# A state-space layer's output taken row by row through DRAM instead of being turned on TensorE

## The chip, the cores and the metric

One core of a Trainium2 chip runs the whole program. The metric is the device time of one execution in microseconds (us), given as the median of several runs. Engines are called as in the profile: PE is TensorE's matmul, PEld its weight load, DVE VectorE, ACT ScalarE, POOL GpSimd, SP SyncE; SPq and ACTq are the DMA queues that SP and ACT issue to.

## The reference

Two stacks of two layers each run over 512 tokens of width 1024. The first stack is attention of two kinds; the change does not touch it. Each layer of the second stack is a feed-forward block, a token mixer and another feed-forward block. The mixer, cut to what matters:

```python
proj = h @ w_in
u, q, k, v, f, g_a, g_b = jnp.split(proj, cuts, axis=-1)
y_ssm = s5_ssm(u, a_re, a_im, log_dt, b_re, b_im, c_re, c_im, d_skip)
z_val, z_gate = jnp.split(jax.nn.gelu(y_ssm) @ glu_w, 2, axis=-1)
y_a = z_val * jax.nn.sigmoid(z_gate)
attn = forgetting_attention(q, k, v, f + forget_b)          # 8 heads of 64
merged = sigmoid(g_a) * y_a + sigmoid(g_b) * (attn @ attn_w_out)
return merged @ w_out
```

`s5_ssm` has 32 groups of 16 channels with 64 complex states each. For every group it computes, over the 512 tokens, `x[t] = lam_bar * x[t-1] + b_bar @ u[t]` and `y[t] = Re(c @ x[t]) + d * u[t]`.

## The kernel before

**The state-space part.** The 512 tokens are 64 chunks of 8 (`NC`, `CH`). For a group, `U[:, g, :]` holds on 128 partitions 8 time steps by 16 channels, and in its 64 columns the chunks. `Mt[:, g, :]` is a 128x128 matrix that takes the 8 steps of a chunk to the same chunk's 8 outputs. `Xr` and `Zi` hold the state at each chunk's start (64 states of one half of the groups on partitions 0 to 63, of the other half on 64 to 127), and `Cr`, `Ci` take it to the 8 outputs. So a group's output is a sum of three fp32 matmuls in PSUM; an fp32 matmul stands in the trace as two instructions, each with a weight load of its own.

`y_product(i)` (i = 0 to 3) does this for 8 groups and writes PSUM bank 5. It holds `U`, `Xr`, `Zi` stationary (64 columns wide) and streams `Mt`, `Cr`, `Ci` (128 columns); two groups, one of each half, write partitions 0 to 63 and 64 to 127 side by side. The result has chunks on partitions. `take_chunk(i)` on ACT copies it to `Yt`. After the fourth, `turn_y(i)` transposes 8 blocks of `Yt` a time on PE, so that channels come onto partitions, and `keep_y(i)` on ACT copies them to `ych`, in which GELU runs (`gelu` on ACT and DVE, L2275 onward). `zh`, `zl`, GELU's result in two parts, feed the products of the GLU after the loop.

**What stands around it.** All this is laid by hand into the attention's loop over `g` = 0 to 15. Each pass transposes the probabilities of two heads' blocks (`turn_probs`, L2030), computes the scores for the pass two further on (`scores`, L1989 to L1994), does a piece of a gate's projection (`gate_parts`, L158 to L160; three instructions for each of 8 tiles of the contraction) and multiplies by V (`attend`, L2042). `y_product` stands in passes 2 to 5, `turn_y` in 6 to 9, GELU from pass 10. Before the loop `taps` on SP fills `Mt` from `Kn` by 32 small DMAs between the loads of the gates' weights. Each engine works its instructions in the order written; semaphores join them. SP issues the loads of the weight ring (`fetch`, L136, slots freed by POOL's `split_lo`, L152) in the order of use. The PSUM bank of each result is fixed by `hold`: the transposed probabilities `("t", j)` use bank 4 alone for j below 20 and banks 4 and 5 in turn after that; the chunk results `("y", i)` and the turned ones `("yt", i)` use bank 5.

The layer is laid out twice (two layers), so everything here happens twice in an execution.

Of the kernel before, what the change touches and what calls it, by code (L numbers as in the profile page):

```python
# [13 lines left out]
P = 128  # L14
# [202 lines left out]
def first_block(nc, block, mem, consts, own, prev, after, bank, xT, xh, xl, l, w_in, g_q, w_q_up, g_kv, w_kv_up,  # L217
# [1165 lines left out]
    params_in=192, dt_spread=1, tanh_r=1, tanh_x=1, sines=2, r_ready=1, x_ready=1, angle_ready=1, c_rows=64,  # L1383
    c_turned=2, b_powers=2, b_turned=8, c_powers=2, k_taps=2, m_cleared=1, u_out=16, u_in=128, injected=4, states=4,
    chunk_out=4, y_turned=4, gelu_square=4, gelu_arg=4, gelu_tanh=4, skip_added=4, z_split=4, f_split=1,
# [16 lines left out]
def second_block(nc, block, mem, consts, own, prev, after, carried, out, bank, xT, xh, xl, l, mod_b, norm_pre,  # L1402
# [3 lines left out]
    ident, mask, ones, eps, u_dram, g_dram = consts  # L1406
# [76 lines left out]
    Yt = mem("Yt", [P, CH, NG // 2, SG], F32, over="Kn")  # L1483
# [63 lines left out]
    for j in range(2 * YS + 16):  # L1547
        hold(("t", j), 4)
    for i in range(4):
        hold(("y", i), 5)  # L1550
    for i in range(4):
        hold(("yt", i), 5)
    for j in range(NI):
        hold(("s", j), j % 4)
        if j >= 2 * YS + 16:
            hold(("t", j), 4 + j % 2)
# [88 lines left out]
    def _(sp):  # L1645

        def parameters():

            sp.dma_start(prow[0:GP, :].rearrange("g (h p) -> g h p", h=2), a_re[bass.ds(l, 1)].rearrange("a (h g) p -> (a g) h p", h=2)).then_inc(s["params_in"], 16)
            sp.dma_start(prow[GP:2 * GP, :].rearrange("g (h p) -> g h p", h=2), a_im[bass.ds(l, 1)].rearrange("a (h g) p -> (a g) h p", h=2)).then_inc(s["params_in"], 16)  # L1650
            for dst, ap in ((Br, b_re), (Bi, b_im)):
                for h in range(2):
                    sp.dma_start(dst[h * SP_:(h + 1) * SP_, :, :], ap[bass.ds(l, 1), h * GP:(h + 1) * GP].rearrange("a g p n -> p (a g) n")).then_inc(s["params_in"], 16)
            with nc.allow_non_contiguous_dma(reason="eight columns and eight numbers"):
                sp.dma_start(ldt[2 * GP:3 * GP, :], log_dt[bass.ds(l, 1)].rearrange("a (h g) -> (a g) h", h=2)).then_inc(s["params_in"], 16)
                sp.dma_start(fw[:, :, :], mix[:, :, M_F:M_F + HF]).then_inc(s["params_in"], 16)
            for a in range(4):
                own = ssm_d[bass.ds(l, 1)].rearrange("a (h q j m) -> a h q j m", h=2, q=2, j=CH)[:, a // 2, a % 2, :, :]
# [130 lines left out]
    def _(pe):  # L1789
# [176 lines left out]
        for part, label in ((Btr, "xr"), (Bti, "xi")):  # L1966
            for i in range(2):
                out = free(pe, (label, i))
                for g8 in range(8):
                    gp = 8 * i + g8  # L1970
                    for h in range(2):
                        r = slice(h * SP_, (h + 1) * SP_)
                        last = nc.tensor.matmul(out[r, g8 * NC:(g8 + 1) * NC], part[:, gp, r], U[:, GP * h + gp, :], start=True, stop=True)
# [22 lines left out]
        def y_product(i):  # L1996
# [4 lines left out]
            for g4 in range(4):  # L2001
                o = [out[half * NC:(half + 1) * NC, g4 * P:(g4 + 1) * P] for half in range(2)]
                at = [16 * half + 4 * i + g4 for half in range(2)]
                for half, g in enumerate(at):
                    nc.tensor.matmul(o[half], U[:, g, :], Mt[:, g, :], start=True, stop=False)
                for x, to in ((Xr, Cr), (Zi, Ci)):
                    for half in range(2):
                        r = slice(half * SP_, half * SP_ + SP_)
                        last = nc.tensor.matmul(o[half], x[r, 4 * i + g4, :], to[r, 4 * i + g4, 0:8, :].rearrange("p j m -> p (j m)"),  # L2009
                                                start=False, stop=x is Zi)  # L2010
            last.then_inc(s["chunk_out"], 1)

        def turn_y(i):

            out = free(pe, ("yt", i))
            half, first = i // 2, i % 2 * 8
            r = slice(half * NC, (half + 1) * NC)
            wait_read(pe, ("y", 3))
            for j in range(CH):
# [888 lines left out]
```

## Time and profile before

| | |
|---|---|
| median of 3 runs | 3393.69 us (3391.75 to 3395.88) |
| the profiled execution's own time | 3391.75 us |
| span of its profile | 3388.7 us |
| mean granted TensorE clock | 0.977 of full speed |
| PE / PEld busy | 96% / 75% |
| DVE / ACT / POOL busy | 62% / 35% / 40% |
| chain that ended last, by engine | PE 51%, DVE 12%, SPq 2%, DMA 2% |
| DMA, mean over the span | 106 GB/s |

In every view times are microseconds from the start of the span. A row of a timeline gives start, length, engine, source line, operation, what it writes and reads, the tile on PE that it uses (rows*columns), its shape and how many neighbouring instructions are merged in it; a bracket gives the idle time before it and what ended it. PE's instructions are pipelined, so a row's length is more than the distance from one start to the next. The distance between starts is what one costs. Where a window is narrow, only the instructions that run in it are in a row, and that shows single starts.

### The profile page before, as it was taken

The numbers are of one execution on the slowest core, as the hardware profiler recorded it, in microseconds if no ns is written. First come the engines' busy times: TensorE is split into PE (matmuls) and PEld (weight loads), VectorE is DVE, ScalarE is ACT, GpSimd is POOL, SyncE is SP. The second block draws the span as 40 slices with busy tenths as digits, with TensorE's granted clock in tenths as the row PEclk, the third lists the DMA queues.
The fourth block names the chain that finished last, engine by engine and source line by source line (L and its number), as shares of the span: only waits on it lengthen the run. The fifth ranks groups of instructions, "written<-read, shape, count | busy, mean of one in ns | idle before, by whom it ended". The sixth has DMA issues, their size and how long they took to land.

```text
span 3388.7 us, 43762 instructions
## 1 busy us (share of the span) xinstructions
PE 3245.6 (96%) x16074; PEld 2541.7 (75%) x16074; DVE 2087.4 (62%) x2758; ACT 1182.2 (35%) x1808; POOL 1347.1 (40%) x565
## 2 busy tenths in 40 slices
PE   8999999999996999999998999999998999989998
PEld 6666787666785888778677888878887876878887
DVE  3877785777785444898378443464459964774422
ACT  3354423354423222433444222432233335332233
POOL 3302343302342445634143444634454531534454
PEclk9999999999997999999999999999998999999999
DMA  4524482524472332577232332333235771423332
GB/s 135 166 76 125 128 252 75 162 84 126 127 223 73 100 98 80 97 117 98 60 106 81 103 96 81 105 87 98 85 90 86 119 111 32 140 75 99 91 85 72
DMA packets 577891, 359.50 MB, mean 106 GB/s; under 512 B 48898, under 2 KB 528588, under 8 KB 577484
## 3 DMA queue, kind: packets, MB, share of 16 engines
q1 hardware_dynamic: 573908, 351.02, 40.3%
q10 hardware_dynamic: 3832, 6.42, 0.5%
q8 instruction: 101, 1.65, 0.2%
q14 instruction: 50, 0.41, 0.0%
HBM read 344.53 MB, written 10.49 MB: 105 GB/s over the span
## 4 chain that ended last, share of the span: by engine, by line
PE 51%; DVE 12%; SPq 2%; DMA 2%; issue 1%; ACT 1%; POOL 1%; ACTq 0%; POOLq 0%; DVEq 0%
PE bank L158 16%; PE bank L160 16%; PE bank L159 16%; SPq L1725 2%; DVE w_s L2349 2%; DMA w_raw<-in_mix_w_in_dram 1%; DVE xT L2464 1%; DVE z_s L2349 1%; DVE tt_s L2349 1%; DVE ct_s L2349 1%; PE bank L2030 1%; PE bank L2009 1%; POOL w_lo L152 1%; DVE y_s L2452 1%; DVE th_s L2471 0%
## 5 line engine op out<-in xcount | busy, mean ns | idle before, releaser
L152 POOL TENSOR_TENSOR w_lo<-w_raw,w_hi 128x1024 fp32r<-128x1024 f32 (+2 forms) x552 | 1339.1, 2432 | 2004.0 <-ACT w_hi L144 1996.0
L158 PE MATMUL bank<-xh,w_lo 128*128 128x512 f32 x2432 | 974.1, 401 | 46.4 <-DVE xl L2429 26.7
L160 PE MATMUL bank<-xh,w_hi 128*128 128x512 f32 x2432 | 962.3, 396 | 0.0
L159 PE MATMUL bank<-xl,w_hi 128*128 128x512 f32 x2432 | 960.8, 395 | 0.0
L144 ACT ACTIVATE w_hi<-w_raw 128x1024 fp32r<-128x1024 f32 (+2 forms) x552 | 565.9, 1028 | 788.9 <-PE bank L160 683.1
L158 PEld LDWEIGHTS bank<-xh,w_lo 128*128 128x128 f32 x2432 | 461.8, 190 | 167.4 <-issue 46.9
L159 PEld LDWEIGHTS bank<-xl,w_hi 128*128 128x128 f32 x2432 | 462.3, 190 | 104.5 <-issue 4.3
L160 PEld LDWEIGHTS bank<-xh,w_hi 128*128 128x128 f32 x2432 | 461.8, 190 | 99.3
L158 PE MATMUL bank<-HH_s,w_lo 128*128 128x512 f32 x704 | 276.1, 392 | 0.0
L160 PE MATMUL bank<-HH_s,w_hi 128*128 128x512 f32 x704 | 275.7, 392 | 0.0
L159 PE MATMUL bank<-HL_s,w_hi 128*128 128x512 f32 x704 | 275.0, 391 | 0.0
L2584 DVE TENSOR_TENSOR th_s<-th_s,bank 128x512 f32<-128x512 f32 x88 | 60.5, 688 | 321.4 <-PE bank L160 320.4
L2588 DVE SCALAR_TENSOR_TENSOR HL_s<-th_s,HH_s 128x512 f32 x88 | 244.1, 2773 | 10.9
L2160 ACT ACTIVATE th_s<-bank 128x512 f32<-128x512 f32 x88 | 52.6, 598 | 385.2 <-PE bank L160 355.7
L2581 DVE SCALAR_TENSOR_TENSOR th_s<-th_s,bank 128x512 f32<-128x512 f32 x88 | 60.5, 687 | 172.6 <-ACT th_s L2160 172.6
L1126 DVE SCALAR_TENSOR_TENSOR macc_b_l<-m_raw_l,cs_l,macc_b_l 128x512 f32<-128x512 f32 x168 | 160.4, 955 | 4.7
L160 PEld LDWEIGHTS bank<-HH_s,w_hi 128*128 128x128 f32 x704 | 132.2, 188 | 29.3
L159 PEld LDWEIGHTS bank<-HL_s,w_hi 128*128 128x128 f32 x704 | 132.2, 188 | 29.0
L158 PEld LDWEIGHTS bank<-HH_s,w_lo 128*128 128x128 f32 x704 | 132.2, 188 | 28.5
L2401 DVE TENSOR_TENSOR tot_sq_s<-tot_sq_s,sqt_s 128x512 f32<-128x512 f32 x36 | 90.1, 2502 | 95.1 <-ACT sqt_s L2114 94.0
L2390 DVE TENSOR_TENSOR ycr_s<-y_s,xT 128x512 f32<-128x512 f32 x35 | 49.1, 1402 | 114.6 <-ACT y_s L2111 114.4
L718 PEld LDWEIGHTS bank<-tables_sb,PX_l 128*128 128x128 f32 x384 | 47.3, 143 | 48.9 <-DVE PX_l L1184 22.4
(509 smaller groups left out, 4392.1 us busy)
## 6 DMA issues: line engine op xcount, KB each, us to landing
w_raw<-in_ffn_w_in_dram SPq DMA_DIRECT2D x176, 512.0 KB, 3.9
m_raw_l<-in_mod_w_dram SPq DMA_DIRECT2D x128, 512.0 KB, 5.0
w_raw<-in_w_in_dram SPq DMA_DIRECT2D x80, 512.0 KB, 4.0
w_raw<-in_mix_w_in_dram SPq DMA_DIRECT2D x64, 512.0 KB, 9.9
w_raw<-in_ffn_w_out_dram SPq DMA_DIRECT2D x64, 384.0 KB, 3.4
w_raw<-in_ffn_w_out_dram SPq DMA_DIRECT2D x64, 320.0 KB, 3.2
m_half_l<-in_mod_w_dram SPq DMA_DIRECT2D x32, 256.0 KB, 2.7
w_raw<-in_w_out_dram SPq DMA_DIRECT2D x16, 512.0 KB, 4.8
```

The lines of the kernel that those rows point to most:

```text
L144: nc.scalar.activation(ring.hi[s][:, 0:width], ring.raw[s][:, 0:width], ACT.Copy).then_inc(ring.hi_done, 1)
L152: nc.gpsimd.tensor_tensor(ring.lo[s][:, 0:width], ring.raw[s][:, 0:width], ring.hi[s][:, 0:width].bitcast(F32), ALU.subtract).then_inc(rin ...
L158: nc.tensor.matmul(out, wl, xh, start=start, stop=False)
L159: nc.tensor.matmul(out, wh, xl, start=False, stop=False)
L160: return nc.tensor.matmul(out, wh, xh, start=False, stop=stop)
L1126: ins = V.scalar_tensor_tensor(macc[:, :], w, cc, macc[:, :], ALU.mult, ALU.add)
L1725: sp.dma_start(to, Kn[32 * a:32 * a + SG, :, t * SG:P]).then_inc(s["m_in"], 16)
L2349: step.done(dve, V.tensor_tensor(out, a, b, op))
L2401: V.tensor_tensor(tot["sq"][:, :], tot["sq"][:, :], sqt[m % 2][:, :], ADD).then_inc(s["y_added"], 1)
L2581: V.scalar_tensor_tensor(t[:, :], t[:, :], 1.0, bank[2 * v], ADD, MUL).then_inc(evac[2 * v], 1)
L2584: V.tensor_tensor(t[:, :], t[:, :], bank[2 * v + 1], MUL).then_inc(evac[2 * v + 1], 1)
L2588: V.scalar_tensor_tensor(HL[:, to, :], t[:, None, :], 0.5, HH[:, to, :].bitcast(F32), MUL, SUB).then_inc(s["hidden"], 1)
```

## The change

The output of the state-space part is computed with channels on partitions at once: `Mt`, `Cr`, `Ci` are stationary (128 columns), `U`, `Xr`, `Zi` stream (64 columns), one group after the other. ACT copies each bank to `Yc` (128 partitions: 8 steps by 16 channels; 32 groups by 64 chunks). To bring the 8 steps of a channel together, SP writes `Yc` to DRAM in 8 DMAs of 16 partitions and, when they have landed, reads it back into `ych` in one. `turn_y` and `keep_y` are gone. Groups are paired even and odd instead of lower and upper half, which changes the layout of the parameters' loads, of the taps' destination and of some slices. The transposed probabilities take banks 4 and 5 in turn from pass 6 on, and in passes 6 to 9 the scores come after both transposes.

```diff
+    Yc = mem("Yc", [P, NG, NC], F32, over="Kn")
-    for j in range(2 * YS + 16):
+    for j in range(2 * YS + 8):
         hold(("t", j), 4)
     for i in range(4):
         hold(("y", i), 5)
-    for i in range(4):
-        hold(("yt", i), 5)
...
+            sp.dma_start(prow[0:GP, :], a_re[bass.ds(l, 1)].rearrange("a (g h) p -> (a g) (h p)", h=2)).then_inc(s["params_in"], 16)
...
             for dst, ap in ((Br, b_re), (Bi, b_im)):
-                for h in range(2):
-                    sp.dma_start(dst[h * SP_:(h + 1) * SP_, :, :], ap[bass.ds(l, 1), h * GP:(h + 1) * GP].rearrange("a g p n -> p (a g) n")).then_inc(s["params_in"], 16)
+                sp.dma_start(dst[:, :, :], ap[bass.ds(l, 1)].rearrange("a (g h) p n -> (h p) (a g) n", h=2)).then_inc(s["params_in"], 16)
...
-                    to = Mt[t * SG:(t + 1) * SG, :, 0:(CH - t) * SG].rearrange("p (h q j) c -> p h q j c", h=2, q=2)[:, a // 2, a % 2, :, :]
+                    to = Mt[t * SG:(t + 1) * SG, :, 0:(CH - t) * SG].rearrange("p (q j h) c -> p q j h c", q=2, h=2)[:, a % 2, :, a // 2, :]
...
         for i in range(3):
             merge_block(i)
+        wait_read(sp, ("y", 3))
+        yv = y_dram.rearrange("(g m) (t c) -> m t g c", m=SG, t=CH)
+        for t in range(CH):
+            sp.dma_start(yv[:, CH - 1 - t, :, :], Yc[t * SG:(t + 1) * SG, :, :]).then_inc(s["y_out"], 16)
+        sp.wait_ge(s["y_out"], since["y_out"] + 16 * 8)
+        sp.dma_start(ych[:, :, :, :].rearrange("p t s c -> p t (s c)"), y_dram.rearrange("(t p) c -> p t c", p=P)).then_inc(s["y_in"], 16)
         for i in range(3, 10):
             merge_block(i)
...
-            for g4 in range(4):
-                o = [out[half * NC:(half + 1) * NC, g4 * P:(g4 + 1) * P] for half in range(2)]
-                at = [16 * half + 4 * i + g4 for half in range(2)]
-                for half, g in enumerate(at):
-                    nc.tensor.matmul(o[half], U[:, g, :], Mt[:, g, :], start=True, stop=False)
-                for x, to in ((Xr, Cr), (Zi, Ci)):
-                    for half in range(2):
...
+            for g8 in range(8):
+                g = 16 * (i // 2) + 2 * g8 + i % 2
+                r = slice(g % 2 * SP_, g % 2 * SP_ + SP_)
+                o = out[:, g8 * NC:(g8 + 1) * NC]
+                nc.tensor.matmul(o, Mt[:, g, :], U[:, g, :], start=True, stop=False)
+                nc.tensor.matmul(o, Cr[r, g // 2, 0:8, :].rearrange("p j m -> p (j m)"), Xr[r, g // 2, :], start=False, stop=False)
+                last = nc.tensor.matmul(o, Ci[r, g // 2, 0:8, :].rearrange("p j m -> p (j m)"), Zi[r, g // 2, :], start=False, stop=True)
             last.then_inc(s["chunk_out"], 1)
-        def turn_y(i):
...
             turn_probs(2 * g)
-            if g < YS + 8:
+            if g < YS + 4:
                 scores(g + 2)
             turn_probs(2 * g + 1)
-            if YS + 8 <= g < NS - 2:
+            if YS + 4 <= g < NS - 2:
                 scores(g + 2)
             if YS <= g < YS + 4:
                 y_product(g - YS)
-            if YS + 4 <= g < YS + 8:
-                turn_y(g - YS - 4)
...
-            read(nc.scalar.activation(Yt[:, :, 4 * i:4 * i + 4, :].rearrange("p j g m -> p g j m"),
-                                      held(("y", i)).rearrange("p (g j m) -> p g j m", g=4, j=CH), ACT.Copy), ("y", i))
+            read(nc.scalar.activation(Yc[:, 16 * (i // 2):16 * (i // 2) + 16, :].rearrange("p (g h) c -> p h g c", h=2)[:, i % 2], held(("y", i)).rearrange("p (g c) -> p g c", g=8), ACT.Copy), ("y", i))
...
             if what == 0 and 0 <= t < 4:
-                wait_read(act, ("yt", 3))
+                act.wait_ge(s["y_in"], since["y_in"] + 16)
                 nc.scalar.activation(gtv[:, t, :, :], ych[:, t, :, :], ACT.Square).then_inc(s["gelu_square"], 1)
```

PE in pass 2, before: the last transposes, two pairs of groups of `y_product(0)` (of four), where `x2` are the two groups side by side and the shape is that of the result.

```order
L2030 MATMUL bank<-tables_sb,th_s_10736 128x128 x3
L2005 MATMUL bank<-Mt_s_10768,U_s_10818 64x128 x2
L2009 MATMUL bank<-Cr_s_10763,Xr_s_10825 64x128 x2
L2009 MATMUL bank<-Ci_s_10764,Zi_s_10824 64x128 x2
L2005 MATMUL bank<-Mt_s_10768,U_s_10818 64x128 x2
```

The same place now, with two of eight groups.

```order
L2018 MATMUL bank<-tables_sb,th_s_10736 128x128 x3
L2008 MATMUL bank<-U_s_10818,Mt_s_10768 128x64
L2009 MATMUL bank<-Xr_s_10825,Cr_s_10763 128x64
L2010 MATMUL bank<-Zi_s_10824,Ci_s_10764 128x64
L2008 MATMUL bank<-U_s_10818,Mt_s_10768 128x64
```

The number of matmuls is the same, 24 in a pass; the change between a product over 128 partitions (`Mt`) and over 64 (`Cr`, `Ci`) comes once a group instead of once a pair of groups.

PE in pass 6, before:

```order
L2030 MATMUL bank<-tables_sb,th_s_10735 128x128 x3
L1989 MATMUL bank<-KT_s_10761,QT_s_10760 128x128 x2
L1992 MATMUL bank<-cum_hl_s_10845,pick_s_10748 128x128 x2
L1994 MATMUL bank<-mask_r_s_10747,ident_r_s_10746 128x128 x2
L2030 MATMUL bank<-tables_sb,th_s_10736 128x128 x3
L2021 MATMUL bank<-tables_sb,Yt_s_10826 128x64 x8
L158 MATMUL bank<-xh,w_lo_60 128x512
```

Of these the row of L2021 is gone, and the second row of L2030 stands right behind the first.

SP's queue behind the taps, now: the loads of the weight ring with the new DMAs among them.

```order
L1687 DMA w_raw_54<-in_glu_w_dram 128x4x128
L1738 DMA y_scratch<-Yc_s_10826 16x32x64
L1738 DMA y_scratch<-Yc_s_10826 16x32x64 x7
L1740 DMA ych_s_10828<-y_scratch 128x4x512
L136 DMA w_raw_55<-in_attn_w_out_dram 128x4x128
```

The load that stood right behind the third load of GLU and output weights (the one of L1690 before) now stands behind nine DMAs and two waits.

## Rows read from the trace of the kernel before

**Rows 1.** The page, part 1: busy time and share of the span
```profile
PE 3245.6 (96%) x16074; PEld 2541.7 (75%) x16074; DVE 2087.4 (62%) x2758; ACT 1182.2 (35%) x1808; POOL 1347.1 (40%) x565
```

**Rows 2.** Windows: stretch, length, busy time of each engine, granted clock, DMA
```profile
1621.00:1627.80 6.80, 4.86 (x14) 3.23 (x14) 1.53 (x4) 2.62 (x7) 2.36 (x1) 0.50 1.02 251
1628.00:1690.00 62.00, 61.81 (x503) 41.85 (x504) 19.42 (x56) 27.43 (x70) 7.09 (x3) 1.00 0.12 37
```

**Rows 3.** Timelines of ACT and PE: the wait in pass 1, both layers
```profile
1621.58 1.06 ACT L144 ACTIVATE w_hi<-w_raw 128x1024 fp32r<-128x1024 f32 x1 [4.73 <-DMA w_raw<-in_mix_w_in_dram]
1622.94 0.45 PE L2030 MATMUL bank<-tables_sb,th_s 128*128 128x128 f32 x1 [5.23 <-ACT PT_s L2301]
2779.86 0.45 PE L2030 MATMUL bank<-tables_sb,th_s 128*128 128x128 f32 x1 [5.36 <-ACT PT_s L2301]
```

**Rows 4.** Timelines of PE, narrow windows: `y_product(0)`, first pair and end
```profile
1634.22 0.27 PE L2030 MATMUL bank<-tables_sb,th_s 128*128 128x128 f32 x1
...
1635.06 0.28 PE L2009 MATMUL bank<-Ci_s,Zi_s 64*64 64x128 f32 x2
1635.17 0.28 PE L2009 MATMUL bank<-Ci_s,Zi_s 64*64 64x128 f32 x2
1635.38 0.33 PE L2005 MATMUL bank<-Mt_s,U_s 128*64 128x128 f32 x2
...
1638.24 0.50 PE L158 MATMUL bank<-xh,w_lo 128*128 128x512 f32 x1
```

**Rows 5.** Timelines of PE, narrow windows: `turn_y(1)` in pass 7
```profile
1674.84 0.27 PE L2030 MATMUL bank<-tables_sb,sqt_s 128*128 128x128 f32 x1
1675.04 0.27 PE L2021 MATMUL bank<-tables_sb,Yt_s 64*128 64x64 f32 x1
1675.16 0.41 PE L2021 MATMUL bank<-tables_sb,Yt_s 64*128 64x64 f32 x4
1675.47 0.29 PE L2021 MATMUL bank<-tables_sb,Yt_s 64*128 64x64 f32 x2
1675.68 0.50 PE L158 MATMUL bank<-xh,w_lo 128*128 128x512 f32 x1
```

**Rows 6.** Timeline of PE: the injection, two 64-column tiles side by side
```profile
1571.56 2.08 PE L1973 MATMUL bank<-U_s,Btr_s 128*64 128x64 f32 x64
1573.48 2.04 PE L1973 MATMUL bank<-U_s,Bti_s 128*64 128x64 f32 x64
```

**Rows 7.** Timelines of ACT and PE: last chunk's copy, first GELU, next use
```profile
1664.37 0.60 ACT L2263 ACTIVATE Yt_s<-bank 128x512 f32<-128x512 f32 x1 [1.95 <-PE bank L2009]
...
1691.47 1.18 ACT L2275 ACTIVATE gt_s<-ych_s 128x512 f32<-128x512 f32 x1
1692.44 0.54 ACT L2301 ACTIVATE PT_s<-bank 128x384 f32<-128x384 f32 x1
1693.60 0.88 PE L2042 MATMUL bank<-PT_s,VT_s 128*64 128x128 f32 x12
```

**Rows 8.** DMAs: KB and us to landing; SP's issue of `U`, its last two
```profile
rope_sb_l<-rotary SPq DMA_DIRECT2D x2, 1024.0 KB, 7.9
u_scratch<-us_s SPq DMA_DIRECT2D x2, 1024.0 KB, 12.9
Mt_s<-Kn_s SPq DMA_DIRECT2D x8, 56.0 KB, 2.7
...
1501.58 8.29 SPq L1720 DMA_DIRECT2D U_s<-u_scratch  x8
...
L1720 SPq DMA_DIRECT2D U_s<-u_scratch x2: 1172/1178/1183, 1507.5 to 1508.7; - x2
DMA to landing us min/median/max: 7.7/7.8/7.9
```

**Rows 9.** Timelines of SP and PE: the load behind the new wait; pass 14
```profile
1670.03 0.37 SPq L136 DMA_DIRECT2D w_raw<-in_attn_w_out_dram  x1
1716.57 1.25 PE L2030 MATMUL bank<-tables_sb,sqt_s 128*128 128x128 f32 x8 [1.27 <-DVE sqt_s L2760]
```

More of the change, by code:

```diff
@@ L1972, in _ @@
                         r = slice(h * SP_, (h + 1) * SP_)
-                        last = nc.tensor.matmul(out[r, g8 * NC:(g8 + 1) * NC], part[:, gp, r], U[:, GP * h + gp, :], start=True, stop=True)
+                        last = nc.tensor.matmul(out[r, g8 * NC:(g8 + 1) * NC], part[:, gp, r], U[:, 2 * gp + h, :], start=True, stop=True)
                 last.then_inc(s["injected"], 1)
@@ L2000, in y_product @@
             out = free(pe, ("y", i))
-            for g4 in range(4):
-                o = [out[half * NC:(half + 1) * NC, g4 * P:(g4 + 1) * P] for half in range(2)]
-                at = [16 * half + 4 * i + g4 for half in range(2)]
-                for half, g in enumerate(at):
-                    nc.tensor.matmul(o[half], U[:, g, :], Mt[:, g, :], start=True, stop=False)
-                for x, to in ((Xr, Cr), (Zi, Ci)):
-                    for half in range(2):
-                        r = slice(half * SP_, half * SP_ + SP_)
-                        last = nc.tensor.matmul(o[half], x[r, 4 * i + g4, :], to[r, 4 * i + g4, 0:8, :].rearrange("p j m -> p (j m)"),
-                                                start=False, stop=x is Zi)
-            last.then_inc(s["chunk_out"], 1)
-        def turn_y(i):
[L2015 to L2019, printed above, removed]
-                t = CH - 1 - j
-                last = nc.tensor.transpose(out[:, t * NC:(t + 1) * NC],
-                                           Yt[r, j, first:first + 8, :].rearrange("p g m -> p (g m)"), ident[r, r])
-            last.then_inc(s["y_turned"], 1)
+            for g8 in range(8):
[5 more added lines that the diff above has]
+                last = nc.tensor.matmul(o, Ci[r, g // 2, 0:8, :].rearrange("p j m -> p (j m)"), Zi[r, g // 2, :], start=False, stop=True)
+            last.then_inc(s["chunk_out"], 1)
         def turn_probs(j):
@@ L2309, in _ @@
                     take_chunk(g - YS)
-                if YS + 4 <= g < YS + 8:
-                    keep_y(g - YS - 4)
                 f, ks = parts[g]
@@ L2847, in program @@
         xl = mem("xl", [P, KT, T], F32R)
-        u_dram = nc.dram_tensor("u_scratch", (SW, T), F32, kind="Internal").ap()
+        u_dram, y_dram = (nc.dram_tensor(x, (SW, T), F32, kind="Internal").ap() for x in ("u_scratch", "y_scratch"))
         g_dram = nc.dram_tensor("g_scratch", (12, P, T), F32, kind="Internal").ap()
@@ L2877, in program @@
             mem.at, mem.tag = behind, f"_s{l}"
-            second_block(nc, block, mem, (ident, mask, ones, eps, u_dram, g_dram), own[l], own[l - 1] if l else None,
+            second_block(nc, block, mem, (ident, mask, ones, eps, u_dram, y_dram, g_dram), own[l], own[l - 1] if l else None,
                          own[l + 1] if l + 1 < DEPTH else None, carried, out, bank, xT, xh, xl, l, *(arg[x] for x in SECOND), mod_cols)
```

25 lines of the change are left out of this document (10 added, 15 removed).

## The prediction

> **What bounds the kernel now.** I read the page first: PE is busy for 96% of the span and no other engine for more than 62% [rows 1]. What counts is therefore PE's own time, wherever PE is not kept waiting. Next, the windows around the change: from 1628 to 1690 us (passes 2 to 9 of the attention's loop in the first layer) PE is busy for 61.81 of 62.00 us, at full clock, while the DMA engines are 12% busy [rows 2]. Just ahead stands the one large wait: in pass 1 PE waits 5.23 us for ACT, which waited 4.73 us for a load of gate weights, and the granted clock is 0.50 (1.2 of 2.4 GHz) for the 6.8 us around it; the second layer repeats the wait with 5.36 us [rows 2, 3]. It stands before everything on PE that the change alters. Behind pass 9 PE has a short wait for DVE of 1.27 us [rows 9]. So each us that PE spends more or less in passes 2 to 9 is a us of the program, once in each of the two layers.
>
> **The chunk products.** Before, a pass of `y_product` lasts from the start of the last transpose, 1634.22, to the gate's first instruction, 1638.24: 4.02 us [rows 4]. How it is made up: two neighbouring instructions in one mode of PE start 0.11 apart (1635.06, 1635.17; two groups side by side, so four of these make one kind of product for a pair). When the tile changes from 64*64 to 128*64 the next start comes 0.21 later (1635.17 to 1635.38) [rows 4], so 0.10 is lost. The first instruction in a new mode also takes 0.12 where the next ones take 0.062 (1675.04 to 1675.16; then five steps to 1675.47) [rows 5], another 0.05. A change of mode costs 0.15, a pair has six steps and two changes: 6 x 0.107 + 2 x 0.155 = 0.95, and four pairs with the 0.2 ahead of the first give the 4.02.
>
> Now there are eight groups in a row, each with two instructions on 128*128 and four on 64*128, every one streaming 64 columns. The 64*128 ones have a row of their own: the old transposes of `Yt` have this tile and this shape, 0.062 a step [rows 5]. All groups of a pass lie on the same half of the partitions, so nothing runs beside them. For 128*128 with 64 columns there is no row. The nearest is the injection, 128*64 with 64 columns, 64 instructions two abreast in 1.92 us, 0.060 a step [rows 6]; the far bound is a step that streams 128 columns, 0.11 [rows 4]. I take 0.062. A change costs 0.09 at the exit (1675.47 plus one step to 1675.68 is 0.15) and 0.05 at the entry [rows 5], 0.145 in all. A group is 6 x 0.062 + 2 x 0.145 = 0.66 us. Eight are 5.30; the first enters from transposes on the same 128*128 tile, 0.11 instead of a change, so the pass is about 5.36. That is 1.34 more than before; eight passes in two layers give **+10.7 us**. Bounds: with 0.11 for the `Mt` steps another +0.77 a pass, +6.1 in all; with free changes a group is 0.37, a pass about 3.2, and the term is -6.4.
>
> The trace shows that a change of mode empties PE: each row pair across one has the extra 0.10 to 0.15. The Trainium skill says the same (TensorEngine Tiling (Array Packing), Key Properties: changing the tiling mode drains TensorE), and its Stationary-Streaming Swap in Performance Considerations speaks against this change: where the streamed side has at most 64 columns, it would swap and use two column tiles, which is the old form. By that rule a pass gets no shorter than 4.02, and the trace agrees in that the old steps run two abreast.
>
> **The transposes that go.** From the last attention transpose (1674.84) to the gate's first instruction (1675.68) a pass with `turn_y` takes 0.84 us [rows 5]; without it the gate follows on the same mode after one step, 0.11. That is 0.73 a pass, eight passes: **-5.8 us**. Moving the scores behind both transposes leaves the number of mode changes as it is. The second bank for the transposes takes away a wait of some 0.2 us in pass 6: **-0.4** for two layers. The bound on both: 0 to 0.5 a pass in either direction, since the scores, and with them DVE's maxima, come about half a step later; these have a pass of slack.
>
> **ACT.** Four `take_chunk` copies stay, of 0.60 [rows 7], four `keep_y` copies of the same size go. ACT is 35% busy [rows 1]; nothing.
>
> **The trip through DRAM.** SP waits for the fourth chunk copy, which ended at 1664.97, and GELU first reads at 1691.47 [rows 7]: 26.5 us. Take off four times 0.73 and 0.2, since PE runs through passes 6 to 9 faster: 23.4. The trip needs: 8 writes of 128 KB in 256-byte pieces, for which the trace has only the reading of `U` in the same pieces and the same number of DMAs. Their issue began at 1501.58 and the last landed 7.9 after 1508.7, 15.0 us in all, behind earlier loads in the queue; in an empty queue I take 2.7 for the first and 1.18 for each of seven more, 11 us [rows 8]. The read-back of 1 MB: 7.9 us as the rotary table's, 12.9 at the worst, as `u_scratch`'s write in a full queue [rows 8]. With 0.3 for the waits: 19 to 23 us, 28 at the far end. I take 19 to 23, which is inside 23.4, so 0 us. Behind SP's wait stands a load of output weights, issued at 1670.03 [rows 9]; it goes some 18 us later, and it is first used behind the last gate's projection in pass 15, while pass 14 is still at work at 1716.57 [rows 9]: 0.
>
> **Parameter loads and taps.** The taps keep their number (32), bytes and wait; only the first four change from 4 KB to 512-byte pieces. Two DMAs fewer are issued in the feed-forward block, where SP runs ahead. I take 0 and keep 2 us either way, because the gate load that PE waits for in pass 1 [rows 3] queues behind the taps.
>
> **Sum.** +10.7 - 5.8 - 0.4 = +4.5 on the profiled execution's 3391.75 (its span of 3388.7 and 3.05 around it): 3396.2. The median of the runs shown is 1.9 above that execution, so **3398 us** is predicted against 3393.69. A measurement of this kernel can tell about 0.2% (6.8 us) from no change; 4.5 us lies within.
>
> **The rivals.**
> *The trip is late* (slower). Place: ACT's wait ahead of the first GELU square in pass 10. It decides once the trip exceeds 23.4 us. ACT works in order, and behind the wait stands the copy that ended at 1692.98 and is used by PE at 1693.60 [rows 7], so PE loses the lateness less 0.6. If the writes run at two thirds of `U`'s reading rate, it lasts 25 to 31 us and is 1 to 7 us late; at 4 PE loses 3.4 in each layer, and if the clock falls behind it as it did after the 5.23 us wait [rows 2, 3], up to 3.4 more: 3398 + 7 to 14, 3405 to 3412; with a trip of 30 us about 3418. For it: the writes are small and no row shows such writes. Against it: the DMA engines are idle there. The Trainium skill states (DMA: Bandwidth & Descriptors, Specifications) that pieces below 512 B make the DMA engine read, modify and write; no row here shows small writes to DRAM, and this rule would make the trip late.
> *Changes of mode are free in the new order* (faster). If accumulating on one PSUM region from 128*128 to 64*128 did not empty PE, the sum is -6.4 - 5.8 - 0.4 = -12.6: 3381. Against it: both directions show the loss, also inside one accumulation [rows 4, 5].
> *PE's time is covered.* If DVE, whose GELU work begins in pass 10, set the end of the loop, PE's 4.5 us would vanish: 3394. Against it: only 1.27 us of waiting [rows 9].
> *The queue shifts.* The gate load of pass 1 lands some us earlier or later through the changed taps: 3398 plus or minus 8.
>
> **How the numbers follow.** Forecast 0.50; late trip 0.22; free changes 0.12; covered 0.06; shifted queue 0.10. The range 3384 to 3414 leaves out most of the free case and the tail of the late one. Faster by over 0.2% (below 3386.9): 0.11 of the free case, some of the shifted queue: 0.15. Slower by over 0.2% (above 3400.5): the late case, a quarter of the forecast's spread (the `Mt` step at 0.11), part of the shifted: 0.39. The rest, 0.46, is the same.
>
> **What would show it.** In the changed trace: a group's starts 0.66 apart in passes 2 to 5, with gaps of about 0.15 between an `Mt` and a `Cr` instruction; `y_product` passes of 5.4 us; no instructions between transposes or scores and the gate in 6 to 9; the last of the writes landed about 11 to 15 us after the fourth chunk copy and ACT without a wait at the first GELU. The prediction is wrong if a group's starts are 0.4 apart, or if ACT waits for the read-back.

## The result, and the profile after

The changed kernel takes 3454.03 us (median of 4 runs, 3451.58 to 3458.00) against 3394.78 for the kernel before on the same chip: ratio 1.0165, 95% interval 1.0152 to 1.0177. By the ratio, which rests on all runs of both, it is slower by some 56 us (the medians shown are 59 apart), outside the predicted range. The span of the profiled execution is 3443.2 us, for 3388.7 before, so it was one of the quicker ones; the comparison of the two traces is made with these spans.

The page of the changed kernel, the busy row, answers to [rows 1]. All the time is PE's: 56 us more busy, and still 96%.

```profile
PE 3301.5 (96%) x16010; PEld 2594.6 (75%) x16010; DVE 2088.4 (61%) x2758; ACT 1178.2 (34%) x1800; POOL 1343.7 (39%) x565
```

The attention's loop, from the first score product to the first product of the GLU, took 112.9 and 113.2 us in the two layers and now takes 138.4 and 140.0. So 52.3 of the 54.5 us between the spans are there. The windows answer to [rows 2]: the stretch, its length, busy time of PE, PEld, DVE, ACT and POOL with counts, the granted clock (0.50 is 1.2 of 2.4 GHz), DMA share and GB/s.

```profile
1622.20:1625.60 3.40, 3.40 (x12) 2.04 (x11) 1.69 (x4) 0.86 (x4) 1.35 (x1) 0.50 0.86 271
1626.00:1635.90 9.90, 9.90 (x66) 7.50 (x67) 3.87 (x12) 3.90 (x12) 0.00 (x0) 1.00 0.02 7
1635.90:1646.10 10.20, 10.20 (x40) 8.22 (x42) 0.00 (x0) 1.42 (x3) 0.00 (x0) 0.50 0.00 0
1646.20:1652.80 6.60, 6.60 (x50) 5.39 (x47) 1.69 (x6) 2.73 (x7) 2.35 (x1) 1.00 0.37 120
1652.90:1663.10 10.20, 10.20 (x38) 8.05 (x39) 0.00 (x0) 0.60 (x1) 0.00 (x0) 0.50 0.00 0
...
1632.00:1692.00 60.00, 60.00 (x290) 47.81 (x288) 8.18 (x25) 11.30 (x30) 2.35 (x1) 0.70 0.04 14
```

and the four passes before:

```profile
1634.20:1664.00 29.80, 29.80 (x287) 19.44 (x287) 8.25 (x25) 11.02 (x29) 2.36 (x1) 1.00 0.09 28
```

Two things stand there. First, PE never waits in the four passes with chunk products, and they last 60 us for some 30. Second, the granted clock falls to 0.50 again and again while PE is shown busy for every bit of it; before, it was 1.00 throughout. Over the whole execution 235.8 us are at half clock for 159.9. In and just behind these passes they are 40.8 us in the first layer and 40.9 in the second, where the kernel before had none; elsewhere they are somewhat fewer.

The timeline of PE in the first pass of products answers to [rows 4]: start, duration, line, operands, tile, shape. At full clock a group takes 1634.81 to 1635.76 = 0.95 us; from 1635.90 on the clock is 0.50, in the middle of the next group's `Mt`.

```profile
1633.86 0.43 PE L2008 MATMUL bank<-U_s,Mt_s 128*128 128x64 f32 x2
1634.22 0.43 PE L2009 MATMUL bank<-Xr_s,Cr_s 64*128 64x64 f32 x2
1634.49 0.38 PE L2010 MATMUL bank<-Zi_s,Ci_s 64*128 64x64 f32 x2
1634.81 0.43 PE L2008 MATMUL bank<-U_s,Mt_s 128*128 128x64 f32 x2
...
1635.76 0.60 PE L2008 MATMUL bank<-U_s,Mt_s 128*128 128x64 f32 x2
1636.29 0.69 PE L2009 MATMUL bank<-Xr_s,Cr_s 64*128 64x64 f32 x2
1636.78 0.63 PE L2010 MATMUL bank<-Zi_s,Ci_s 64*128 64x64 f32 x2
```

The chain of waits over 1632 to 1692 us gives the new products 64.6% of the time:

```profile
by line: PE bank L2009 24.8%; PE bank L2008 23.2%; PE bank L2010 16.6%; PE bank L158 8.4%; PE bank L160 5.7%; PE bank L159 5.7%; PE bank L2030 5.4%; PE bank L2018 4.2%; PE bank L1992 4.2%; PE bank L1997 1.9%; PE bank L1995 0.9%
```

PE's one large wait ahead of them, of 5.23 and 5.36 us in [rows 3], is now 2.7 and 4.6 (what waited, for whom, total us, times, longest):

```profile
PE bank L2018 <- ACT PT_s L2282: 2.7, 1, 2.7
PE bank L2018 <- ACT PT_s L2282: 4.6, 1, 4.6
```

The transposes of [rows 5] are gone; in a pass behind the products the scores' last row is followed by the gate's first instruction, 0.28 us from start to start:

```profile
1703.44 0.44 PE L1997 MATMUL bank<-mask_r_s,ident_r_s 128*128 128x128 f32 x2
1703.72 0.45 PE L158 MATMUL bank<-xh,w_lo 128*128 128x512 f32 x1
```

The trip through DRAM answers to [rows 7, 8]: the last copy on ACT, SP's writes and read-back, and the first GELU square.

```profile
1691.83 0.60 ACT L2249 ACTIVATE Yc_s<-bank 128x512 f32<-128x512 f32 x1 [7.51 <-PE bank L2010]
...
1692.45 7.97 SPq L1738 DMA_DIRECT2D y_scratch<-Yc_s  x8
1703.24 0.38 SPq L1740 DMA_DIRECT2D ych_s<-y_scratch  x1
...
1717.84 1.18 ACT L2256 ACTIVATE gt_s<-ych_s 128x512 f32<-128x512 f32 x1
...
y_scratch<-Yc_s SPq DMA_DIRECT2D x8, 128.0 KB, 4.1
ych_s<-y_scratch SPq DMA_DIRECT2D x1, 1024.0 KB, 5.8
```

The writes were complete 10.8 us after the copy (1703.24), the read-back 5.8 later at 1709.0; ACT came for it 8.8 us after that and did not wait.

### The profile page after: what moved, and what is told of

Its sections match the earlier page's. It is cut to its first block, busy times and chain, and to the rows that moved or that the text cites. A ratio compares the mean times of both kernels' runs of the same rounds, so it can differ in the third digit from the quotient of the medians.

```text
span 3443.2 us, 43632 instructions
## 1 busy us (share of the span) xinstructions
PE 3301.5 (96%) x16010; PEld 2594.6 (75%) x16010; DVE 2088.4 (61%) x2758; ACT 1178.2 (34%) x1800; POOL 1343.7 (39%) x565
## 4 chain that ended last, share of the span: by engine, by line
PE 57%; DVE 6%; DMA 2%; SPq 1%; ACT 1%; POOL 1%; issue 1%; ACTq 0%; POOLq 0%; DVEq 0%
PE bank L158 17%; PE bank L160 17%; PE bank L159 17%; DMA w_raw<-in_mix_w_in_dram 2%; SPq L1722 1%; PE bank L2009 1%; PE bank L2008 1%; POOL w_lo L152 1%; DVE xT L2443 1%; DVE w_s L2328 1%; PE bank L2030 1%; PE bank L2018 1%; PE bank L2010 1%; PE bank L1992 0%; DVE y_s L2431 0%
## 5 line engine op out<-in xcount | busy, mean ns | idle before, releaser
L2567 DVE SCALAR_TENSOR_TENSOR HL_s<-th_s,HH_s 128x512 f32 x88 | 243.8, 2771 | 10.9
L2729 DVE TENSOR_REDUCE nm_s<-bank 128x1 f32<-128x128 f32 (+3 forms) x64 | 28.4, 485 | 123.1 <-PE bank L1997 123.1
```

The source lines that it names most:

```text
L2567: V.scalar_tensor_tensor(HL[:, to, :], t[:, None, :], 0.5, HH[:, to, :].bitcast(F32), MUL, SUB).then_inc(s["hidden"], 1)
```

## The experiments

Two questions were open: what makes a step of the new products 0.11 us and not 0.062, and what makes the clock fall. The edits below are to `y_product` alone, unless said otherwise. A pass is given from the first start of a chunk product to the last: 3.61 us in the kernel before. The median of before beside each batch was 3395.8 to 3397.6.

### One group at a time

```diff
-            for g4 in range(4):
...
+            for g8 in range(8):
+                g4, half = divmod(g8, 2)
...
```
`Mt`, `Cr` and `Ci` come for one half's group, then for the other's.

> The kernel before, with the two groups of a pair one after the other and not two abreast; same tiles, same 64 weight columns, same 128 streamed ones. A step is then 0.107 as before, but for one group: a pass of products is 8 x (6 x 0.107 + 0.31) = 7.6 us for 4.02, as long and as thinly filled as in the changed kernel. Theory A (the granted clock falls because PE spends several us at a time in sparse products with changes of mode): half-clock stretches of about 10 us from the first products of each layer on, 235 us of them in all as in the changed kernel for 160 before, and 3455 to 3465. Theory B (it falls because of the new shape, 128 weight columns for 64 streamed): the clock stays where it was in the kernel before, and only the 8 x 3.6 us are paid: 3424. Either way the step is 0.107.

Measured: 3428.59 us, ratio 1.0098 (1.0073 to 1.0123). The passes are 7.32 us. The window of all four:

```profile
1637.00:1681.50 44.50, 44.50 (x287) 28.76 (x286) 8.01 (x24) 11.00 (x29) 2.35 (x1) 1.00 0.06 19
```

The clock is 1.00 in passes as long as those of the changed kernel would be at full clock (8 x 0.95 us) and with as many changes of mode. Theory A falls here, and the time is near Theory B's 3424. The time is what the steps say: 8 x (7.32 - 3.61) = 29.7, measured 31.2. That is also what the steps of the changed kernel alone cost it, since a group of its products takes the same 0.95.

### The groups spread over the pass

```diff
-                y_product(g - YS)
-            gate_parts(g)
+                f, ks = parts[g]
+                ks = list(ks)
+                for n, k in enumerate(ks):
...
+                    gate(f, [k])
```
The cut line calls the products of two to four groups. A pass has only two or three tiles of the gate's projection, so what was run is four groups, three gate instructions, four groups and three more, or 3, 3 and 2 groups with three gate instructions behind each.

> The changed kernel, with the eight groups of a pass spread between the gate's products of that pass (two or three groups, then a block of gate products, and so on) in place of all eight in a row; same instructions, same count of mode changes. Theory A (a long sparse stretch makes the clock fall): the products are diluted with dense gate work, the clock stays at 1.0 in passes 2 to 5 and the time is that of the step alone, 3394.8 + 8 x 3.6 - 6.2 = 3417, in a range of 3415 to 3422. Theory B (it is the shape or the amount of such work, wherever it stands): half-clock stretches stay and the time is near 3454.

Measured: 3456.70 us, ratio 1.0182 (1.0157 to 1.0208), as the changed kernel. The window of the four passes:

```profile
1630.20:1691.00 60.80, 60.80 (x287) 47.54 (x285) 8.14 (x25) 11.00 (x29) 2.36 (x1) 0.69 0.04 14
```

A clock of 0.69 for 0.70: so few of the gate's products in between do not help. By itself this is weak against Theory A, since up to four groups still stand in a row.

### The weights in two halves

```diff
-                nc.tensor.matmul(o, Mt[:, g, :], U[:, g, :], start=True, stop=False)
+                for c in (slice(0, 64), slice(64, P)):
+                    nc.tensor.matmul(out[c, g8 * NC:(g8 + 1) * NC], Mt[:, g, c], U[:, g, :], start=True, stop=False)
```
The `Cr` and `Ci` products are cut in the same way.

> The changed kernel, with each product cut into two column tiles of 64 weight columns (128*64 and 64*64) that run two abreast; same results, same layout, 96 instructions a pass for 48, each streaming 64 columns. Theory A, first part (the step of 0.112 is the load of 128 weight columns, not the 64 streamed ones): a pair of steps goes down to about 0.060 as in the injection, a group to 6 x 0.060 + 2 x 0.145 = 0.65 and a pass to 5.3; if the clock then stays at 1.0 the time is 3394.8 + 8 x 1.3 - 6.2 = 3399, and with the clock falling as in the changed kernel 3420 to 3435. Theory C (a 64-column fp32 product takes 0.112 in any form): pass 7.6 us and 3454.

Measured: 3411.15 us, ratio 1.0035 (1.0020 to 1.0050), with runs from 3400 to 3417. PE's timeline at full clock, and the window of the four passes:

```profile
1644.74 0.34 PE L2008 MATMUL bank<-U_s,Mt_s 128*64 128x64 f32 x4
1645.00 0.33 PE L2011 MATMUL bank<-Xr_s,Cr_s 64*64 64x64 f32 x4
1645.17 0.28 PE L2011 MATMUL bank<-Zi_s,Ci_s 64*64 64x64 f32 x4
1645.38 0.34 PE L2008 MATMUL bank<-U_s,Mt_s 128*64 128x64 f32 x4
...
1644.70:1688.00 43.30, 43.30 (x482) 31.82 (x482) 8.08 (x24) 11.73 (x30) 2.35 (x1) 0.80 0.07 20
```

A group takes 1644.74 to 1645.38 = 0.64 us for 0.95, with the same 64 streamed columns and twice the instructions. So the 0.112 belonged to the 128 weight columns, and Theory C falls. The clock is 0.80, between the two kernels, and the time lies between the two forecasts, 3399 and 3420. Theory B, that it takes 128 weight columns for 64 streamed, does not cover this form, which has 64 and loses some of the clock.

### Streaming less

```diff
-                o = out[:, g8 * NC:(g8 + 1) * NC]
+                o, h = out[:, g8 * NC:(g8 + 1) * NC], out[:, g8 * NC:g8 * NC + NC // 2]
...
+                nc.tensor.matmul(h, Cr[r, g // 2, 0:8, :].rearrange("p j m -> p (j m)"), Xr[r, g // 2, 0:NC // 2], start=False, stop=False)
...
```
The same for `Ci`.

> The changed kernel, with the Cr and Ci products streaming 32 columns for 64 (half of the carried-over part is left out of the results). If the load of 128 weight columns sets the step, the Cr and Ci steps stay at 0.112 and a group at 0.95 at full clock; if the streamed columns set it, they go to about 0.056 and a group to 0.73. By theory D the clock falls at least as much as in the changed kernel and the time is 3454 to 3462; by the streamed-columns reading of the step it is 3454 - 8 x 1.8 = 3440 or less.

Measured: 3451.62 us (two runs), ratio 1.0156 (1.0135 to 1.0176). PE's timeline at full clock, and the window of the four passes:

```profile
1647.69 0.43 PE L2008 MATMUL bank<-U_s,Mt_s 128*128 128x64 f32 x2
1648.06 0.40 PE L2009 MATMUL bank<-Xr_s,Cr_s 64*128 64x32 f32 x2
1648.30 0.38 PE L2010 MATMUL bank<-Zi_s,Ci_s 64*128 64x32 f32 x2
1648.62 0.43 PE L2008 MATMUL bank<-U_s,Mt_s 128*128 128x64 f32 x2
...
1646.90:1704.00 57.10, 57.10 (x284) 46.62 (x282) 8.10 (x24) 11.11 (x29) 2.35 (x1) 0.71 0.05 15
```

The group still takes 0.93 us. Half the streamed columns in four of six steps buy 0.02, so the streamed columns do not set the step. The clock is 0.71 for 0.70: streaming less made it fall no further.

### Streaming more, with the same weights

```diff
-                o = out[:, g8 * NC:(g8 + 1) * NC]
-                nc.tensor.matmul(o, Mt[:, g, :], U[:, g, :], start=True, stop=False)
...
+                o = out[:, min(g8, 6) * NC:(min(g8, 6) + 2) * NC]
+                nc.tensor.matmul(o, Mt[:, g, :], U[:, a:a + 2, :].rearrange("p g c -> p (g c)"), start=True, stop=False)
...
```
The same for `Cr` and `Ci`; `a` is `min(g, 30)`.

> The changed kernel, with each of the 384 chunk products streaming 128 columns (its own group's 64 and the neighbour's) for 64, into overlapping pieces of the bank; the weights are the same 128 columns. The results of the chunk products are changed by it, nothing else. If the step is the load of 128 weight columns (0.112), it hides the longer streaming (0.107 for 128 columns, as in the kernel before) and a pass stays at 7.6 us at full clock. Theory D (the granted clock falls where PE streams for too small a part of the time: 6 x 0.053 of a group's 0.95 us in the changed kernel, 6 x 0.107 of 0.95 in the kernel before and in the one-at-a-time form, which kept it): the clock stays at 1.0 in passes 2 to 5, and the time is 3397 + 29 - 6 = 3420, in a range of 3414 to 3425, although more is streamed. Theory E (loading 128 weight columns, or this order of modes, makes it fall): half-clock stretches as in the changed kernel, 3450 to 3460. If instead the 64 streamed columns set the step of 0.112, it doubles here and the time is above 3470.

Measured: 3423.20 us, ratio 1.0074 (1.0059 to 1.0090). PE's timeline, and the window of the four passes:

```profile
1634.85 0.49 PE L2009 MATMUL bank<-U_s,Mt_s 128*128 128x128 f32 x2
1635.27 0.48 PE L2010 MATMUL bank<-Xr_s,Cr_s 64*128 64x128 f32 x2
1635.59 0.38 PE L2011 MATMUL bank<-Zi_s,Ci_s 64*128 64x128 f32 x2
1635.90 0.49 PE L2009 MATMUL bank<-U_s,Mt_s 128*128 128x128 f32 x2
...
1631.80:1680.00 48.20, 48.20 (x290) 36.00 (x289) 8.10 (x25) 11.45 (x30) 2.36 (x1) 1.00 0.06 18
```

This is the clearest run of the study. The same 128 weight columns, the same order of modes, the same number of instructions, twice the streaming, and the kernel is 31 us faster than the changed one. The group is 0.1 us longer (1.05), but the clock is 1.00, and the time is near Theory D's 3420. Theory E falls: neither the load of 128 weight columns nor the order of modes makes the clock fall by itself. Since the wide passes are 8 x 0.1 = 0.8 us longer each at full clock, 6.4 in all, the fallen clock costs the changed kernel some 31 + 6 = 37 us. The half-clock time says about the same: (235.8 - 159.9) / 2 = 38, if work at half clock takes twice as long. A gate product nearly does (0.43 from start to start for 0.23), a group of chunk products less so (1.66 for 0.95).

### The old form, thinned

```diff
-                        last = nc.tensor.matmul(o[half], x[r, 4 * i + g4, :], to[r, 4 * i + g4, 0:8, :]...,
+                        last = nc.tensor.matmul(o[half][:, 0:32], x[r, 4 * i + g4, :], to[r, 4 * i + g4, 0:2, :]...,
```

> The kernel before, with the Cr and Ci products streaming 32 of their 128 columns (three quarters of the carried-over part is left out of the results). Less work, in the old tiles and with the old 64 weight columns. A pair of groups is 2 x 0.107 + 4 x 0.060 + 0.31 = 0.76 us, of which PE streams (2 x 0.107 + 4 x 0.027) = 0.32, 42% (67% in the kernel before, 34% in the changed one, 49% in the split form that lost some of the clock). Theory D (the granted clock follows the streamed share, whatever the shape of the weights): half-clock stretches appear in passes 2 to 5 of a kernel that never had them, and the time is not below 3393 and up to 3410, for less work. Theory F (only forms with the chunks as the streamed side, or 128 weight columns, fall): the clock stays and the time is 3397 - 8 x 0.76 = 3391.

Measured: 3389.67 us, ratio 0.9985 (0.9975 to 0.9995), 6.1 below before; Theory F's 3391. The window of its four passes has a clock of 1.00:

```profile
1639.80:1666.00 26.20, 26.20 (x288) 17.93 (x287) 8.04 (x24) 11.02 (x29) 2.36 (x1) 1.00 0.10 32
```

So Theory D, as a share of the time in a group, falls as well: this form streams a smaller part of its time than the split form, and keeps the clock.

### The same, twice over, and the new form, halved

```diff
-            for g4 in range(4):
+            for g4 in (0, 1, 2, 3, 0, 1, 2, 3):
```

> The kernel before with the Cr and Ci products streaming 32 of 128 columns (three quarters of the carried-over part is left out), and all products of a pass made twice, into the same bank. Old tiles, 64 weight columns, two abreast; a pass of products is 5.8 us from first start to last (2.73 for the single set). Theory D2 (what counts is how much such thinly streamed work comes in a pass, in whatever shape): half-clock stretches in passes 2 to 5 as in the changed kernel or the split form, and 3425 to 3450. Theory E (it takes 128 weight columns, or the chunks as the streamed side): the clock stays, and the time is the once-thinned form's 3390 + 8 x 3.06 = 3414.

Measured: 3405.97 us, ratio 1.0028 (1.0014 to 1.0041), passes of 5.62 us. The changed kernel with four groups a pass for eight:

```diff
-            for g8 in range(8):
...
+            for g4 in range(4):
...
+                o, h = out[:, g4 * P:(g4 + 1) * P], out[:, g4 * P:g4 * P + NC]
+                nc.tensor.matmul(o, Mt[:, g, :], U[:, g:g + 2, :].rearrange("p g c -> p (g c)"), start=True, stop=False)
...
```
`Mt` streams two groups' columns, `Cr` and `Ci` one's, into `h`.

> The changed kernel with the products of four of the eight groups of a pass left out (Mt then streams two groups' columns at once, so that the bank is filled; the results of the chunk products are changed). Weights of 128 columns, the chunks as the streamed side, 4 x 0.95 to 1.0 us of products a pass. Theory D2 (the amount of thinly streamed work in a pass): no half-clock stretches in passes 2 to 5, and the time is 3454 less all of the loss, 3397 - 6.2 = 3390. Theory E (128 weight columns or the chunks as the streamed side): half-clock stretches stay, fewer of them, and the time is 3405 to 3425.

Measured: 3392.75 us, ratio 0.9995 (0.9985 to 1.0004), passes of 3.71 us. The windows of the four passes of the two, first the thinned form twice over:

```profile
1637.20:1675.00 37.80, 37.80 (x480) 26.12 (x480) 8.04 (x24) 11.05 (x30) 2.35 (x1) 1.00 0.07 23
```

and the halved new form:

```profile
1634.00:1667.00 33.00, 33.00 (x192) 24.40 (x190) 8.12 (x25) 11.02 (x29) 2.36 (x1) 0.90 0.08 25
```

Long passes of thin products in the old form keep the clock, against Theory D2. In the new form even half as many still lose some of it (0.90), against D2 again, though less than all eight do (0.70), and the time is near D2's figure and below Theory E's 3405. The first run is also 7 us below the 3413 that its steps say (3389.7 + 8 x 2.89); the second layer's loop grew by 5.9 us only, for 10.9 in the first, as PE's wait in pass 1 shrank from 4.6 to 1.7 us there. The clock is the rest of it. Around that wait it was 0.50 for 6.8 us in the form thinned once, and it stayed at 1.00 in the form twice over:

```profile
2780.10:2786.90 6.80, 4.78 (x14) 3.26 (x14) 1.54 (x4) 2.62 (x7) 2.37 (x1) 0.50 1.03 287
2775.00:2797.00 22.00, 20.26 (x109) 14.42 (x107) 9.28 (x24) 8.70 (x24) 7.03 (x3) 1.00 0.93 157
```

The nine gate products there then take 2.2 us for 4.1. So 2.9 us of wait and some 2 of clock make up most of the 5.7 that are missing there; why the wait was shorter is open.

### The trip made longer

```diff
-        for t in range(CH):
-            sp.dma_start(yv[:, CH - 1 - t, :, :], Yc[t * SG:(t + 1) * SG, :, :]).then_inc(s["y_out"], 16)
+        for again in range(2):
+            for t in range(CH):
+                sp.dma_start(yv[:, CH - 1 - t, :, :], Yc[t * SG:(t + 1) * SG, :, :]).then_inc(s["y_out"], 16)
+            sp.wait_ge(s["y_out"], since["y_out"] + 16 * 8 * (again + 1))
```

> The changed kernel, with the eight writes of the chunks to DRAM made twice, one set behind the other, ahead of the read-back; same result. If the trip had 8.8 us to spare, as the trace shows (the read-back landed 1709.0, the first GELU read at 1717.8), another 10.8 us of writes makes it about 2 us late: ACT waits about 2 us ahead of the first square in each layer, PE loses at most that, and the time stays within 3454 to 3460. If the trip was already part of the lost time (rival: queue and DRAM), the time grows by most of 2 x 10.8, to 3470 or more.

Measured: 3460.66 us (3446.15 to 3462.66), ratio 1.0168 (1.0146 to 1.0190), as the changed kernel. ACT's wait:

```profile
ACT gt_s L2257 <- DMA ych_s<-y_scratch: 1.5, 1, 1.5
```

Twice the writes make ACT 1.5 us late (1.1 in the second layer). The time did not grow to the 3470 or more of the rival. The single trip had room, and ACT did not wait for it.

### Fewer changes of mode

The kernel before with every second pair in another order:

```diff
+                kinds = ((Xr, Cr), (Zi, Ci), (U, Mt)) if g4 % 2 else ((U, Mt), (Xr, Cr), (Zi, Ci))
```

> The kernel before, with every second pair of groups in the order Cr, Ci, Mt, so that neighbours share a mode: 6 changes of mode a pass for 9. If a change costs 0.155 each, as read from the trace, a pass is 3.55 us for 4.02 and the time 3394.8 - 8 x 0.46 = 3391.1 (-0.11%). If the order within an accumulation costs nothing or the loss sits elsewhere: 3394.8, pass 4.02.

Measured: 3393.94 us, ratio 0.9994 (0.9982 to 1.0006), and measured again 3392.94 us, 0.9994 (0.9985 to 1.0003). The passes went from 3.61 to 3.16 us, 0.45 shorter, so three changes cost 0.15 each as read in [rows 4]. The time goes 3 us the same way, but neither interval leaves out no change.

The same order in the split form of the changed kernel:

```diff
...
+                kinds = ((Xr, Cr), (Zi, Ci), (U, Mt)) if g8 % 2 else ((U, Mt), (Xr, Cr), (Zi, Ci))
+                for n, (x, w) in enumerate(kinds):
+                    for c in (slice(0, 64), slice(64, P)):
...
```

> The split form of the changed kernel with neighbours that share a mode, once more beside the kernel before with the same order. Its passes are 0.36 us longer from first start to last than before's (3.97 for 3.61), and the transposes of 0.73 a pass are gone: 8 x (0.36 - 0.73) - 0.4 = -3.4 us, ratio 0.9990, if that is all. The earlier run showed 0.9965: if that holds, some 8 us more come from somewhere else (the granted clock, or the waits around pass 1), and the two traces side by side should show where.

Measured: 3388.01 us, ratio 0.9981 (0.9971 to 0.9991); an earlier run of the same kernel gave 3386.71 us, 0.9965 (0.9951 to 0.9978). It is faster than the changed kernel and, by 0.2 to 0.35%, than the one before. PE's timeline, and the window of the four passes:

```profile
1641.13 0.28 PE L2014 MATMUL bank<-Xr_s,Cr_s 64*64 64x64 f32 x4
1641.25 0.28 PE L2014 MATMUL bank<-Zi_s,Ci_s 64*64 64x64 f32 x4
1641.46 0.45 PE L2014 MATMUL bank<-U_s,Mt_s 128*64 128x64 f32 x8
1641.85 0.33 PE L2014 MATMUL bank<-Xr_s,Cr_s 64*64 64x64 f32 x4
...
1639.60:1671.00 31.40, 31.40 (x481) 24.05 (x481) 8.03 (x24) 11.25 (x30) 2.36 (x1) 1.00 0.09 27
```

Two groups' `Mt` products stand in one row of 8, and the clock is 1.00 where the split form without this order had 0.80. The sum: passes 8 x (3.97 - 3.61) = +2.9, transposes -5.8, bank -0.4, and PE's two waits in pass 1 are 4.0 and 2.2 us for the 5.2 and 5.4 of [rows 3], -4.4: together -7.7, measured -7.8. The shorter waits would account for the extra that its expectation left open; they are read from one execution of each.

This form has every other part of the change: the new layout, the trip through DRAM, the banks, no transposes. So what made the changed kernel slow is the form and the order of its chunk products alone.

## Why the prediction was wrong

**The place was right.** PE sets the time, the change acts in passes 2 to 9 of each layer's loop, and what PE spends there is paid in full: 52.3 of the spans' 54.5 us are in the loop.

**The step of a product failed (+10.7).** "I take 0.062", from the transposes in [rows 5], was wrong; measured 0.112 in the `Mt` and in the `Cr` and `Ci` products. The bound stated (0.11) was granted to the `Mt` steps alone. The reason it failed: an fp32 transpose is no guide to an fp32 product. The weight loads of the two could have been compared in the trace of before. There, on tiles with the same 128 weight columns, the loads of the transposes are a run of eight in 0.57 us, 0.06 apart, and one lasts 0.14; the load of a gate product, which is no transpose, lasts 0.19, and the next one starts 0.11 later. The timeline of PEld in the kernel before:

```profile
1674.73 0.14 PEld L2030 LDWEIGHTS bank<-tables_sb,sqt_s 128*128 128x128 f32 x1
1675.04 0.57 PEld L2021 LDWEIGHTS bank<-tables_sb,Yt_s 64*128 64x128 f32 x8 [0.17 <-issue]
1675.68 0.19 PEld L158 LDWEIGHTS bank<-xh,w_lo 128*128 128x128 f32 x1
1675.79 0.19 PEld L159 LDWEIGHTS bank<-xl,w_hi 128*128 128x128 f32 x1
```

and in the changed kernel, two loads of a product in 0.30, so 0.11 apart:

```profile
1634.81 0.30 PEld L2008 LDWEIGHTS bank<-U_s,Mt_s 128*128 128x128 f32 x2
1635.17 0.29 PEld L2009 LDWEIGHTS bank<-Xr_s,Cr_s 64*128 64x128 f32 x2
```

The term is 8 x (7.3 - 3.6) = +29.7 and not +10.7. The kernel before streamed 128 columns (0.107) over a load of 64; the change turned that round, and the load became the longer of the two. The Trainium skill has a rule that would have given the step: TensorE: Matmul & The Clock Gate, the section LDWEIGHTS (loading the stationary operand), has the load grow with the number of weight columns alone, by columns / 1.2 ns, whatever the contraction. An estimate from it is 107 ns for 128 columns and 53 for 64. The products agree: 0.112 and, in the split form, 0.060. The transposes do not, with 0.06 for 128 columns. The swap that the prediction named from the Trainium skill (TensorEngine Tiling (Array Packing), Performance Considerations) pointed the same way: the form with 64 streamed columns lost, 0.95 us for one group against 0.95 for two.

**The change of mode (0.145) held.** In the changed kernel a group of 0.95 less six steps of 0.112 leaves 0.28 for two changes, and [rows 4]'s 0.155 gave the 0.45 that the reordered kernel before saved a pass.

**There was no term for the clock.** This is the step that failed most. The prediction let the granted clock fall only behind a wait and put it at nothing in passes 2 to 9. It fell while PE was shown busy without a break, 10.2 us at a time, and this costs some 37 us, the largest term of all. The Trainium skill (TensorE: Matmul & The Clock Gate, What's actually happening) has a gate that sets the clock by how busy PE has been of late; here the PE row is busy in all of it, at either clock, so a busy row did not keep the clock.

**The rest.** Transposes gone, -5.8: nothing contradicts it, and the sum of the split form in the new order closes with it. Parameter loads and taps, 0 with 2 us either way: PE's waits in pass 1 sum to 7.3 us for 10.6, a gain of 3.3, and between 5.7 and 8.9 in every kernel with the new layout, against 9.4 to 10.6 in those with the old, but for one with 6.6 (the thinned form twice over). The DRAM trip at 19 to 23 us: 16.6, shorter than its range and hidden as forecast. The Trainium skill's rule on pieces below 512 B (DMA: Bandwidth & Descriptors, Specifications), which the prediction read as a late trip, did not make it late. The pieces of 256 bytes were slow ones, though: the writes of 1 MB took 10.8 us with the DMA engines 75% busy at 122 GB/s, the read-back 5.8 us with 68% at 228 GB/s. Whether that is reading, modifying and writing, no run here shows. The sum with the sizes measured, and the -5.8 and -0.4 as forecast: +29.7 - 5.8 - 0.4 - 3.3 + 37 = +57, against the measured ratio's 56.

**The rivals.** The late trip fell with the trace and with the doubled writes. Free changes of mode fell with the group of 0.95 us. That PE's time is covered fell with the loop, which grew by all that PE spent more. The shifted queue was there, but small and to the better. None of them was the one that came.

**What is shown of the clock, and what isn't.** The granted clock in the four passes with products of the first layer, by form:

| form | weight x streamed columns | pass, us | clock | time, us |
|---|---|---|---|---|
| before | 64 x 128, two abreast | 3.61 | 1.00 | 3394.8 |
| one at a time | 64 x 128 | 7.32 | 1.00 | 3428.6 |
| before, neighbours in one mode | 64 x 128, two abreast | 3.16 | 1.00 | 3393.9 |
| before, thinned | 64 x 128 and 64 x 32, two abreast | 2.73 | 1.00 | 3389.7 |
| before, thinned, twice over | 64 x 128 and 64 x 32, two abreast | 5.62 | 1.00 | 3406.0 |
| new, streaming more | 128 x 128 | 8.15 | 1.00 | 3423.2 |
| split, neighbours in one mode | 64 x 64, two abreast | 3.97 | 1.00 | 3388.0 |
| split | 64 x 64, two abreast | 5.0 to 6.0 | 0.80 | 3411.2 |
| new, half of the groups | 128 x 128 and 128 x 64 | 3.71 | 0.90 | 3392.8 |
| changed kernel | 128 x 64 | 8.8 to 10.9 | 0.70 | 3454.0 |
| new, streaming less | 128 x 64 and 128 x 32 | 8.3 to 9.7 | 0.71 | 3451.6 |

Shown is that more streaming over the same weights brings the clock back, that fewer changes of mode bring it back in the split form, and that the length of a pass does not decide. The theories of length (A), of the load of 128 weight columns or the order of modes (E), of the streamed share in a group (D) and of the amount of thin work in a pass (D2) each have a row against them. Theory F has none: in every form that lost some of the clock the chunks are the streamed side. It is no full account either, since they are so too in the split form with neighbours in one mode and in the one that streams more, and both kept the clock. Which quantity orders all rows is not settled.

## What to carry to other kernels

Before turning a product round, put three numbers beside each other for either form: the load of its weight columns, the streaming of its columns, and the changes of mode. In these runs the longer of the first two was the step, and the load of an fp32 product had to be read from a product, not from a transpose. Where a phase of many small products in changing modes is to run on PE, expect the granted clock to be part of the price, read it by window in the profile, and do not trust a busy PE row. Order neighbours so that they share a mode: it adds no instruction, and here it saved 0.45 us a pass in the old form (3 us of the whole, which the measurement cannot tell from nothing) and, in the split form, 1 us or more a pass and the clock, 3411 to 3388 us.

## What the runs showed of the hardware that was not expected

- The granted clock fell to 0.50 with PE busy for 10.2 of 10.2 us and PEld for 8.2 (the window at 1635.90).
- Streaming twice as many columns made a kernel 31 us faster than the changed one (3423 for 3454), since the clock stayed at 1.00.
- Halving a product into two column tiles of 64 weight columns, two abreast, is faster than one of 128: 0.64 us a group for 0.95, with twice the instructions.
- The loads for fp32 transposes on 128 columns come 0.06 us apart, those for fp32 products 0.11.
